# Projecting the pooled columns inside the attention of a two-layer decoder trunk

## What was changed

`uc0` and `uc1` leave the list of projections that run ahead of the attention. TensorE runs them behind the fourth and the eighth step (n = 3 and n = 7), behind that step's product with the values; ScalarE copies each result at the same place in its own program. The last transposes of values (`vb1`), which stood behind `uc0`, now stand right behind `vb1`'s projection. The order of the banks follows. GpSimd's program is not changed.

```diff
+FIRST, BETWEEN = PROJECTIONS[:-2], {3: "uc0", 7: "uc1"}
...
-        for name in PROJECTIONS:
+        for name in FIRST:
...
+        if waiting:
+            add(("vt", l, waiting))
...
+            if n in BETWEEN:
+                add(("z", l, BETWEEN[n]))
...
-                for name in PROJECTIONS:
+                for name in FIRST:
                     project(l, name)
...
+                transpose_values(l, waiting)
...
                     if v:
                         values_of(l, v, n - 1)
+                    if n in BETWEEN:
+                        project(l, BETWEEN[n])
                     if tr:
                         transpose_heads(l, tr)
...
-                for name in PROJECTIONS:
+                for name in FIRST:
...
-                    elif name in VALUES:
+                    else:
                         drain(nc.scalar.copy(v_cols[:, VALUES.index(name), :], o[:, 0:T]), key)
-                    else:
-                        drain(nc.scalar.copy(pool_u[:, int(name[2]), N_META:PADDED], o[:, 0:T]), key)
...
+                rows_of_values(l, waiting)
...
+                    if n in BETWEEN:
+                        name = BETWEEN[n]
+                        o = full(act, ("z", l, name))
+                        drain(nc.scalar.copy(pool_u[:, int(name[2]), N_META:PADDED], o[:, 0:T]), ("z", l, name))
...
-                for name in PROJECTIONS:
+                for name in FIRST:
```

## What the kernel has to compute

```python
h = rmsnorm(h_res, g_mix[l])
z = h @ w_in[l]
qa, ka, va, qb, kb, vb, uc = jnp.split(z, splits, axis=-1)
...
o_a = sliding_window_attention(...)   # 8 heads, window 128
o_b = diff_attention(...)             # 4 heads, two score maps each
...
o_c = multiscale_pool(uc, w_pool[l], pool_scale[l])
mix = jnp.concatenate([o_a.astype(h.dtype), o_b.astype(h.dtype), o_c.astype(h.dtype)], axis=-1)
h_res = h_res + mix @ w_out[l]
```

## Baseline

| | |
|---|---|
| median of 3 runs | 1516.91 us (1515.41 to 1517.14) |
| profiled execution | 1515.77 us, span 1514.1 us |
| TensorE busy | 1432.5 us (95%) |
| VectorE busy | 1191.7 us (79%) |
| ScalarE busy | 1001.6 us (66%) |
| GpSimd busy | 104.7 us (7%) |
| HBM | 289 GB/s over the span |

### One profiled run, no edit

How to read it: one execution, slowest core, us unless ns; L and a number is a source line. 1 busy time by engine, 2 the same in 40 slices (tenths; PEclk the granted TensorE clock), 3 DMA queues, 4 the chain that set the end, 5 groups by cost and what they waited for, 6 DMA issues and landing times.

```text
span 1514.1 us, 22806 instructions
## 1 busy us (share of the span) xinstructions
PE 1432.5 (95%) x7750; PEld 1230.9 (81%) x7750; DVE 1191.7 (79%) x1493; ACT 1001.6 (66%) x1331; POOL 104.7 (7%) x115
## 2 busy tenths in 40 slices
PE   6888899999888899999999999999999999999994
PEld 5878799999877788888878878878878878887883
DVE  5857555544768589988989888989889998898984
ACT  4445444443544387787777778777878778878773
POOL 0180000000135010000000000000000000000001
PEclk8999899999999999999999999999999999999998
DMA  9700496455320599999999999999999999999942
GB/s 322 196 1 1 174 376 215 153 182 169 120 75 1 189 401 393 393 397 393 393 395 394 377 357 395 361 362 394 378 351 389 374 365 377 380 373 366 387 161 98
DMA packets 207320, 438.27 MB, mean 289 GB/s; under 512 B 7000, under 2 KB 55300, under 8 KB 207256
## 3 DMA queue, kind: packets, MB, share of 16 engines
q1 hardware_dynamic: 200400, 412.18, 75.3%
q0 software_dynamic: 6304, 23.78, 4.5%
q10 hardware_dynamic: 552, 1.47, 0.3%
HBM read 420.54 MB, written 16.87 MB: 289 GB/s over the span
## 4 chain that ended last, share of the span: by engine, by line
PE 64%; DVE 3%; issue 3%; ACT 1%; DMA 0%; POOL 0%; POOLq 0%; DVEq 0%; ACTq 0%
PE bank L1149 14%; PE bank L1147 13%; PE bank L1148 13%; PE bank L1174 6%; PE bank L1176 6%; PE bank L1175 6%; PE bank L1159 1%; ACT w_hi L1409 1%; DVE te_lo L1777 0%; PE bank L1115 0%; PE bank L924 0%; PE bank L974 0%; DMA ring<-y_scratch,row_u 0%; PE bank L976 0%; PE bank L975 0%
## 5 line engine op out<-in xcount | busy, mean ns | idle before, releaser
L1738 DVE TENSOR_TENSOR w_lo<-ring,w_hi 128x1024 fp32r<-128x1024 f32 x672 | 799.1, 1222 | 97.2 <-ACT w_hi L1409 81.7
L1409 ACT CAST w_hi<-ring 128x1024 fp32r<-128x1024 f32 x672 | 699.6, 1053 | 172.6 <-PE bank L1149 94.5
L1147 PE MATMUL bank<-w_hi,te_hi 128*128 128x512 f32 x896 | 353.9, 395 | 1.4 <-issue 1.4
L1149 PE MATMUL bank<-w_hi,te_lo 128*128 128x512 f32 x896 | 350.3, 391 | 0.0
L1148 PE MATMUL bank<-w_lo,te_hi 128*128 128x512 f32 x896 | 349.4, 390 | 0.0
L1149 PEld LDWEIGHTS bank<-w_hi,te_lo 128*128 128x128 f32 x896 | 168.2, 188 | 35.8
L1147 PEld LDWEIGHTS bank<-w_hi,te_hi 128*128 128x128 f32 x896 | 168.4, 188 | 35.4 <-issue 1.6
L1148 PEld LDWEIGHTS bank<-w_lo,te_hi 128*128 128x128 f32 x896 | 168.5, 188 | 34.1
L1502 DVE TENSOR_TENSOR t_lo<-ring,t_hi 128x1024 fp32r<-128x1024 f32 (+1 forms) x95 | 112.4, 1200 | 98.3 <-ACT t_hi L1240 98.3
L1174 PE MATMUL bank<-w_hi,hid_hi 128*128 128x512 f32 x448 | 179.3, 400 | 2.3 <-DVE hid_lo L1834 2.3
L1176 PE MATMUL bank<-w_hi,hid_lo 128*128 128x512 f32 x448 | 177.1, 395 | 0.0
(11 more groups left out here) (219 smaller groups left out, 1784.0 us busy)
## 6 DMA issues: line engine op xcount, KB each, us to landing
ring<-in_w_exp_gate SPq DMA_DIRECT2D x112, 1024.0 KB, 7.6
ring<-in_w_exp_up SPq DMA_DIRECT2D x112, 1024.0 KB, 8.0
ring<-in_w_exp_down SPq DMA_DIRECT2D x112, 1024.0 KB, 7.6
ring<-in_w_in SPq DMA_DIRECT2D x14, 1024.0 KB, 8.4
ring<-in_w_ffn_gate SPq DMA_DIRECT2D x11, 1024.0 KB, 11.7
ring<-in_w_ffn_up SPq DMA_DIRECT2D x11, 1024.0 KB, 10.9
x_scratch<-work POOLq DMA_DIRECT2D x2, 4352.0 KB, 27.5
ring<-in_w_out SPq DMA_DIRECT2D x8, 1024.0 KB, 5.3
```

Of the source, the lines that this page charges most:

```text
L1147: pe.matmul(o[:, :], te_hi[:, k, :], hi[:, cols], start=k == 0, stop=False)
L1149: ins = pe.matmul(o[:, :], te_lo[:, k, :], hi[:, cols], start=False, stop=k == KT - 1)
L1409: nc.scalar.copy(w_hi[:, n % SLOTS, :], unit_weights(n)).then_inc(unit_rounded, 1)
L1738: V.tensor_tensor(w_lo[:, n % SLOTS, :], unit_weights(n), w_hi[:, n % SLOTS, :].bitcast(F32), ALU.subtract).then_inc(unit_split, 1)
```

## On the chip

Slower: a run takes 0.69% more time than it did.

The changed kernel takes 1526.48 us (1526.03 to 1527.70, 4 runs), the kernel before 1516.16 us in the same session: a ratio of 1.0069, 95% interval 1.0057 to 1.0082, or 10.3 us more. The profiled execution took 1527.70 us with a span of 1526.1 us.

The account below looks back on a forecast made before the run. TensorE was taken as the limit in the A steps, with GpSimd slowing VectorE in the B steps the larger term. 2 x (-5.5 + 6.1 + 3) + 1, about +8 us, less 1 for slack: +7, 1524.0 us, range 1516.5 to 1530.0.

Parts of the forecast that it names:

- Ahead of the attention: Stretch before the first scores: without the two projections, scores start near 77.2 instead of 82.71, about 5.5 us earlier per layer.
- The wait for the bank: Ahead of the attention, TensorE waits for a bank until 73.83; this wait was claimed to stay without the two projections.
- Inside the attention: A steps: TensorE is the limit, with little room, so each projection costs nearly its full 3 us, 6.1 us per layer.
- a low clock in layer 0: Layer 0, first projection: the light meta steps may leave the clock low when it runs; 1 us put on that.
- GpSimd against the B steps: About 9 us of GpSimd's work moves onto three or four B steps, slowing VectorE 0.8 to 1 us each: +3 us per layer.
- the steps of the A heads hardly use operations between SBUF tiles: A steps hardly use VectorE operations between SBUF tiles, which GpSimd slows; the B steps use two or three each.
- The pooled result: Pooled result, due near 473.5, comes at about 474: a wait of half a microsecond.
- slack of TensorE in the B steps: B steps: 1 us taken off the sum for slack that TensorE had there.
- The strongest way to the other side: Projections hide first-step latency, slower VectorE operations stay behind TensorE's products; two or three us gained per layer, 1512 us; faster 0.13.

## Review

### Why the prediction was right in direction and short in size

The forecast was slower, 1524.0 us in a range of 1516.5 to 1530.0 us; the kernel takes 1526.5 us, 10.3 us (0.69%) more than before.

**The main cause** is that GpSimd's 36.5 us of work per layer on the output weights and the pooling starts when the second pooled tile has been copied, and that this start moved behind the eighth step. So more of the work falls on operations of VectorE with both inputs in SBUF that TensorE waits for: those of the B heads' steps, and in layer 1 also two that close an A group of heads. Such an operation waits until the GpSimd instruction that is running ends: in layer 0 an operation of 0.23 us took 2.40 us. With the projections left ahead of the attention and GpSimd's start alone moved behind the ninth step's scores, the kernel took 1526.7 us against 1517.4 us before, ratio 1.0067, and the change as a whole has 1.0069. With a quarter of GpSimd's units done earlier and all else as in the changed kernel, the ratio was 1.0029.

**Ahead of the attention: 5.5 us per layer was forecast.** The scores came 6.73 us earlier in layer 0, of which 0.66 us was there already before the changed part, and 7.63 us earlier in layer 1 against the same layer's earlier projections. The wait for the bank stayed, as forecast (2.62 us in front of the last transposes). The mechanism was right and the size too small: 6.1 and 7.6 us; the transposes, key duplications and copies behind that wait took 2.8 us where 3.2 us had been put.

**Inside the attention: the two projections were forecast to cost 6.1 us per layer, plus 1 us for a low clock in layer 0.** From the first scores to the ninth step's, layer 0 took 11.85 us in place of 4.63 us and layer 1 13.51 us in place of 5.96 us: 7.2 and 7.6 us more. Nearly nothing was hidden, as forecast. The lower clock cost in both layers, not in layer 0 alone: the first projection took 4.75 and 4.53 us, the second 3.09 and 3.08 us, and the granted clock in the two stretches was 0.77 and 0.79 of full speed. Against that, TensorE ran the next A steps of layer 0 at full clock, where the kernel before had 0.70 between 88 and 96 us; the way from the ninth step to the first B scores took 18.1 us in place of 21.1 us, 3 us that the forecast did not have. So the move of the projections by itself, counted up to the B heads, gave about 2 us in layer 0, and nothing in layer 1 up to its first scores of 256 keys.

**GpSimd against the B steps: three or four more blocked steps at 0.8 to 1 us each, 3 us per layer, were forecast. This is the term that was mis-sized.** From the first B scores to the first output product layer 0 took 22.65 us in place of 15.15 us, and layer 1 from its first scores of 256 keys to the second half of the output products 51.8 us in place of 47.3 us: 7.5 and 4.5 us, 12 us in all where 6 had been forecast. The two layers missed in different ways.

In layer 0 the price was too low. Four steps were caught in place of two, and in that stretch their two operations with both inputs in SBUF took 11.6 us in place of 5.0 us. The steps fell into GpSimd's beat of 3.4 us per unit, where the kernel before had 1.4 to 2.7 us from one transpose to the next: VectorE's product on 16 columns took 2.40 us instead of 0.23 us, as its start met the start of GpSimd's subtraction of 2.34 us.

In layer 1 the steps were not the main loss: seven were caught in place of five, and the same operations took 12.7 us in place of 11.6 us. The forecast had said that the steps of the A heads hardly use operations between SBUF tiles. They have two where a group closes, and these, on 8 columns, took 1.79 and 2.11 us in place of 0.16 and 0.49 us; TensorE then waited 1.91 and 2.54 us for VectorE, where it had waited 0.28 and 0.92 us. That is 3.2 of the 4.5 us. With GpSimd's start alone moved, the same two took 1.85 and 2.12 us, and with GpSimd's subtractions cut into four pieces 0.60 and 0.49 us.

While TensorE waited in layer 0, its granted clock fell as well, to 0.56 of full speed in the stretch of 22.65 us (0.77 before); what this cost by itself was not measured. The Trainium skill says in "SBUF — State Buffer", section "SBUF: two separate sides", that VectorE and GpSimd share a port pair that is an exclusive lock held for a whole instruction; a VectorE operation with two SBUF inputs and a GpSimd operation that reads SBUF contend for it, and the later one blocks fully. The traces agree, with 2.40 us for an operation that ended when GpSimd's did; and with GpSimd's subtraction cut into four pieces the same operation took 0.69 us, which a split of bandwidth would not have done.

**The pooled result: a wait of half a microsecond.** This wait, forecast for the pooled differences, did not come: in layer 1 they were ready at 478.1 us and TensorE took them up at 480.0 us without a wait, as the B steps had been slowed too.

**1 us taken off for slack of TensorE in the B steps** did not show: in layer 0 VectorE was busy 5.9 us longer and the stretch grew by 7.5 us.

**How much of the total was luck.** Two misses partly cancelled. Up to the B heads the change gave about 4 us more than forecast, and GpSimd's work against VectorE's cost about 7 us more (12 us, where 6 us less 1 us for slack had been put). Had the first part come as forecast, the kernel would have taken some 4 us more than it did, about the upper end of the range of 1530.0 us.

**The strongest way to the other side** was that TensorE's products would hide the slower VectorE operations. In layer 0's first B steps there are no products yet, and the slow operations stood in front of the transposes with waits of up to 1.9 us; only behind the first output product of layer 0, when GpSimd had stopped at 125 us, did both kernels run alike (30.9 us and 30.5 us to the next landmark).

What stays open is whether the move of the projections would make the kernel faster if GpSimd's work did not move with it. The landmarks of the traces point to about 2 us, but by the times (ratios 1.0069 for the change and 1.0067 with GpSimd's start alone moved) no such gain is shown. Even with a quarter of GpSimd's units done early the kernel was slower than before.

### What to carry to other kernels

A transfer of work between stages also moves everything that waits for its result; list the engines whose start hangs on the moved tile, and what they will then run against, before counting the idle time that is filled. Where GpSimd works on SBUF for tens of microseconds, put it against stages whose VectorE operations read from PSUM, and keep it off those with two SBUF inputs; look for small ones too, since one on 8 columns took 2.11 us in place of 0.49 us. If it can't be placed, shorter GpSimd instructions bound each wait, at the price of a longer GpSimd time.

### What the runs showed of the hardware that was not expected

VectorE's bias-and-minimum operation, with one input in PSUM and one in SBUF, was not slowed by GpSimd: 0.43 us on 272 columns beside GpSimd in layer 1 of the kernel before, 0.43 to 0.44 us in layer 0 without it. A one-column operation with SBUF inputs took up to 1.85 us beside GpSimd (with GpSimd's start alone moved) and 0.22 us without.

A blocked operation is logged as busy. VectorE's busy time rose from 1191.7 to 1201.1 us, about as much as the kernel's time, with not one instruction more; with GpSimd's start alone moved it was 1200.0 us, and with two of GpSimd's eight units done early 1194.6 us.

Four subtractions of 256 columns took GpSimd 2.78 us, one of 1024 columns 2.35 us.
